# Norms that leave their rows scaled alone, with weight and offset applied as columns, in a four-layer fused kernel

### What does this kernel compute?

```python
# first block, i = 0, 1
hn = modulate(rms_norm(x, norm_tm_g[i]), sh_t, sc_t)
x = x + ga_t[:, None, :] * mixer(hn)               # rwkv7_mix for i = 0, dilated_attention_mix for i = 1
hn = modulate(rms_norm(x, norm_cm_g[i]), sh_c, sc_c)
x = x + ga_c[:, None, :] * hier_moe(hn, ...)       # 32 experts, top 2 inside the best of 4 groups
...
x = rms_norm(x, final_g)
# second block, i = 0, 1
mix = token_mixers(x, ...)
x = layer_norm(ALPHA * x + mix, ln1_g[i], ln1_b[i])
ffn = hierarchical_moe(x, ...)
ple = sigmoid(x @ w_ple_gate[i]) * (p[i] @ w_ple[i])
x = layer_norm(ALPHA * x + ffn + ple, ln2_g[i], ln2_b[i])
```

### What was edited?

The rest state of the tokens changes. A norm scales rows by their statistic alone, and weight and offset are applied as per-partition columns at the copy from PSUM to `k.xT`; `k.x` gets weight and offset (and, ahead of the norm after a mixer of the second block, the factor ALPHA) afterwards, on VectorE, while products run. Statistics are taken from the sums: the experts' PSUM sums begin with `x` (or ALPHA times `x`) by a matmul with the identity (or a diagonal of ALPHA) where they began with zeros, and `ple` is added to them by four matmuls after round 1, so that the residual additions go. In the first block the gate is multiplied into the experts' output at its move out of PSUM, both halves on VectorE. ScalarE scales the second tile, VectorE the first, and the transposes go tile by tile. The fillers are gone. The small loads of the first phase are split over several semaphores, and ten weight units (1 MB each) are asked for at the end of the recurrent mixer, before its last phase is done. Cut to its core:

```diff
...
+WHILE_FINISHING = 10
...
+            late = 2 if name in ("rwo", "first1") and len(k.slots) - k.starts["rwo"] < WHILE_FINISHING else None
+            pair = min(ring[::2], key=lambda at: (at == late, max(k.last[at:at + 2])))
...
+    small = (*b.early, *columns[2:])
+    n_early = 16 * len(small)
...
-                    vec.wait_ge(k.early_landed.sem, k.early_landed.at(n_early + 16))
+                    vec.wait_ge(k.lora_landed.sem, k.lora_landed.at(16))
...
-def keep_awake(k, pe, bank_, n):
-    for _ in range(n):
-        pe.matmul(k.ps[:, bank_, 0:P], k.ident[:, :], k.ident[:, :], start=True, stop=True)
...
-def add_gated(k, vec, link, which, scratch):
-    tmp = scratch.rearrange("p (t d) -> p t d", t=TILES)
-    link(vec.tensor_tensor(tmp, bank(k, 0, 4).rearrange("p (t d) -> p t d", t=TILES),
-                           k.gate_row[:, which:which + 1, :].to_broadcast([P, TILES, D]), MUL))
-    link(vec.tensor_tensor(k.x[:, :, :], k.x[:, :, :], tmp, ADD))
...
+        @block.sync
+        def _(sp):
+            for z in range(2):
+                reached(sp, k.output_copied[z], 2 * NB)
+                job_made(sp, "gate", z, NB - 1)
+            n = k.starts["rwo"] + WHILE_FINISHING
+            assert not {2, 3} & {at for at, _, _ in k.slots[k.starts["rwo"]:n]}
+            issue(k, sp, n)
...
-            pe.matmul(k.ps[:, b, :], zero, k.places[:, :], start=True, stop=True)
+            pe.matmul(k.ps[:, b, :], k.ident[:, :] if first else weigh, k.x[:, b // 2, (b % 2) * HALF:(b % 2 + 1) * HALF],
+                      start=True, stop=True)
...
-def gate_route_phase(k, i, name, ple):
+def gate_route_phase(k, i, name, ple, move, row, off):
...
             transposes(k, pe, k.x, K8, 0).then_inc(k.pe_done.sem, 1)
-            keep_awake(k, pe, 6, 7)
             pe.wait_ge(k.vec_done.sem, k.vec_done.at(1))
             pe.wait_ge(k.act_done.sem, k.act_done.at(1))
             r.logits(pe)
+            pe.wait_ge(k.act_done.sem, k.act_done.at(2))
             project_tokens(k, pe, range(n0, n0 + 4), k.xT, K8, D, 1, tile_done=k.tile_done,
                            ready=lambda u: r.ranks(pe) if u == 2 else None)
             r.start_sums(pe)
...
-            act.wait_ge(k.pe_done.sem, k.pe_done.at(1))
-            for s in range(K8 // 2, K8):
-                t = k.ps[:, s // 2, (s % 2) * T:(s % 2 + 1) * T]
-                k.act_chain.mark(act.activation(k.xT[:, s, :], t, ACT.Copy))
-            act.wait_ge(k.act_chain.sem, k.act_chain.n)
+            move_normed_act(k, act, 2, 0)
             act.sem_inc(k.act_done.sem, 1)
+            move(act)
+            act.sem_inc(k.act_done.sem, 1)
+            r.exponents(act)
+            act.wait_ge(k.vec_done.sem, k.vec_done.at(2))
             r.copy_rows(act)
-            r.exponents(act)
...
-            vec.wait_ge(k.pe_done.sem, k.pe_done.at(1))
-            for s in range(K8 // 2):
-                t = k.ps[:, s // 2, (s % 2) * T:(s % 2 + 1) * T]
-                k.vec_chain.mark(vec.tensor_copy(k.xT[:, s, :], t))
-            vec.wait_ge(k.vec_chain.sem, k.vec_chain.n)
+            move_normed_vec(k, vec, 2, 0)
+            vec.sem_inc(k.vec_done.sem, 1)
+            vec.wait_ge(k.rows_landed.sem, k.rows_landed.at(32))
+            for v, op in ((row, MUL), (off, ADD)):
+                k.vec_chain.link(vec, vec.tensor_tensor(k.x[:, :, :], k.x[:, :, :], v3(v, 1, D).to_broadcast([P, TILES, D]), op))
             vec.sem_inc(k.vec_done.sem, 1)
             r.choose(vec)
...
+                if q == 1 and extra is not None:
+                    for b in range(4):
+                        pe.matmul(k.ps[:, b, :], k.ident[:, :], extra[:, b // 2, (b % 2) * HALF:(b % 2 + 1) * HALF],
+                                  start=False, stop=True, skip_group_check=True)
...
-                wait_pair(act, k.out_half, q)
-                act.activation(out[:, 0:HALF], k.ps[:, 4, :], ACT.Copy).then_inc(k.out_moved0.sem, 1)
+                if i >= DEPTH:
+                    wait_pair(act, k.out_half, q)
+                    act.activation(out[:, 0:HALF], k.ps[:, 4, :], ACT.Copy).then_inc(k.out_moved0.sem, 1)
...
+                    wait_pair(vec, k.out_half, q)
+                    vec.tensor_tensor(out[:, 0:HALF], k.ps[:, 4, :], k.gate_row[:, 1, 0:HALF], MUL).then_inc(k.out_moved0.sem, 1)
                 vec.wait_ge(k.used_second, seconds_used(q))
-                vec.tensor_copy(out[:, HALF:D], k.ps[:, 5, :]).then_inc(k.out_moved1.sem, 1)
+                if i < DEPTH:
+                    ins = vec.tensor_tensor(out[:, HALF:D], k.ps[:, 5, :], k.gate_row[:, 1, HALF:D], MUL)
+                else:
+                    ins = vec.tensor_copy(out[:, HALF:D], k.ps[:, 5, :])
+                ins.then_inc(k.out_moved1.sem, 1)
...
-def moe_residual_phase(k, i):
+def moe_sums_phase(k):
     with k.nc.Block() as block:
         @block.vector
         def _(vec):
-            link = lambda ins: k.vec_chain.link(vec, ins)
-            add_gated(k, vec, link, 1, k.region[:, 0:TILES * D])
+            k.vec_chain.link(vec, vec.tensor_copy(k.x[:, 0], bank(k, 0, 2)))
+        @block.scalar
+        def _(act):
+            k.act_chain.link(act, act.activation(k.x[:, 1], bank(k, 2, 2), ACT.Copy))
...
+def turn_normed(k, pe, scaled):
+    for tile in range(TILES):
+        if tile == 0:
+            pe.wait_ge(k.vec_done.sem, k.vec_done.at(scaled))
+        else:
+            pe.wait_ge(k.act_done.sem, k.act_done.at(3))
+        for s in range(K8):
+            mm = pe.transpose(k.ps[:, 4 + s // 2, (s % 2) * T + tile * P:(s % 2) * T + (tile + 1) * P],
+                              k.x[:, tile, s:K8 * P:K8], k.ident[:, :])
+    mm.then_inc(k.pe_done.sem, 1)
...
+def move_normed_act(k, act, n, bank0):
+    act.wait_ge(k.columns_landed.sem, k.columns_landed.at(16 * n))
+    act.wait_ge(k.pe_done.sem, k.pe_done.at(1))
+    for s in range(K8 // 2, K8):
+        t = k.ps[:, bank0 + s // 2, (s % 2) * T:(s % 2 + 1) * T]
+        if n == 2:
+            ins = act.activation(k.xT[:, s, :], t, ACT.Identity, scale=k.scale_col[:, 0, s:s + 1], bias=k.scale_col[:, 1, s:s + 1])
+        else:
+            ins = act.activation(k.xT[:, s, :], t, ACT.Copy, scale=k.scale_col[:, 0, s:s + 1])
+        k.act_chain.mark(ins)
+    act.wait_ge(k.act_chain.sem, k.act_chain.n)
...
+def move_normed_vec(k, vec, n, bank0):
+    vec.wait_ge(k.columns_landed.sem, k.columns_landed.at(16 * n))
+    vec.wait_ge(k.pe_done.sem, k.pe_done.at(1))
+    for s in range(K8 // 2):
+        t = k.ps[:, bank0 + s // 2, (s % 2) * T:(s % 2 + 1) * T]
+        if n == 2:
+            ins = vec.tensor_scalar(k.xT[:, s, :], t, k.scale_col[:, 0, s:s + 1], k.scale_col[:, 1, s:s + 1], MUL, ADD)
...
+        @block.tensor
+        def _(pe):
+            turn_normed(k, pe, 3)
...
+            act.wait_ge(k.vec_done.sem, k.vec_done.at(2))
+            act.activation(k.x[:, 1], k.x[:, 1], ACT.Copy, scale=ss[:, 1:2]).then_inc(k.act_done.sem, 2)
+            move_normed_act(k, act, 1, 4)
...
             link(vec.reciprocal(ss, ss))
-            for tile in range(TILES):
-                link(vec.scalar_tensor_tensor(out=k.x[:, tile], in0=k.x[:, tile], scalar=ss[:, tile:tile + 1], in1=row,
-                                              op0=MUL, op1=MUL))
...
+            vec.sem_inc(k.vec_done.sem, 1)
+            link(vec.tensor_scalar(k.x[:, 0], k.x[:, 0], ss[:, 0:1], None, MUL))
+            vec.sem_inc(k.vec_done.sem, 1)
+            move_normed_vec(k, vec, 1, 4)
...
+            if features:
+                turn_normed(k, pe, 4)
...
-            if embed is not None:
-                embed.move(act)
+            if plain:
+                act.wait_ge(k.vec_done.sem, k.vec_done.at(3))
+                act.activation(k.x[:, 1], k.x[:, 1], ACT.Copy, scale=var[:, 1:2]).then_inc(k.act_done.sem, 1)
+            if features:
+                move_normed_act(k, act, 2, 4)
...
-                link(vec.scalar_tensor_tensor(out=k.x[:, tile], in0=k.x[:, tile], scalar=ALPHA, in1=bank(k, 2 * tile, 2),
-                                              op0=MUL, op1=ADD))
-                if extra is not None:
-                    link(vec.tensor_tensor(k.x[:, tile], k.x[:, tile], extra[:, tile], ADD))
+                if product is not None and tile == 1:
+                    link(vec.tensor_tensor(k.x[:, tile], k.x[:, tile], bank(k, 2 * tile, 2), ADD))
                 if tile == 1:
                     vec.sem_inc(k.vec_done.sem, 1)
-            link(vec.tensor_reduce(mean[:, 0:1], k.x[:, 0], X, ADD))
+            if product is not None:
+                link(vec.tensor_tensor_reduce(k.x[:, 0], k.x[:, 0], bank(k, 0, 2), 1.0, 0.0, ADD, ADD, mean[:, 0:1]))
+            else:
+                link(vec.tensor_reduce(mean[:, 0:1], sums(0), X, ADD))
...
+            if plain:
+                vec.sem_inc(k.vec_done.sem, 1)
+                link(vec.tensor_scalar(k.x[:, 0], k.x[:, 0], var[:, 0:1], None, MUL))
+            else:
```

(87 more changed lines are left out.)

69 lines of the change are left out of this document (39 added, 30 removed).

### Where does the old version spend its time?

How to read it: one execution, slowest core, us unless ns; L and a number is a source line. 1 busy time by engine, 2 the same in 40 slices (tenths; PEclk the granted TensorE clock), 3 DMA queues, 4 the chain that set the end, 5 groups by cost and what they waited for, 6 DMA issues and landing times. The chain is left out here.

```text
span 2517.1 us, 40277 instructions
## 1 busy us (share of the span) xinstructions
PE 2238.0 (89%) x17385; PEld 1325.6 (53%) x17385; DVE 858.6 (34%) x1697; ACT 419.2 (17%) x763; POOL 22.2 (1%) x114
## 2 busy tenths in 40 slices
PE   4979999679987999997998799999988799899986
PEld 3749888354435677664443345454443455454432
DVE  5875776631114021334111253132111352132112
ACT  1023432010000000221000123121000224021001
POOL 0000000000000000000000000000000000000000
PEclk7989999879998999997999899999999899999998
DMA  9900000679996665215999533466999433567995
GB/s 375 331 1 4 3 4 4 265 288 421 420 420 261 222 228 184 101 53 217 422 420 421 201 124 117 178 246 238 421 421 396 137 119 117 192 245 301 421 421 212
DMA packets 138913, 602.17 MB, mean 239 GB/s; under 512 B 33832, under 2 KB 36968, under 8 KB 83952
## 3 DMA queue, kind: packets, MB, share of 16 engines
q1 hardware_dynamic: 126480, 591.64, 59.9%
q10 hardware_dynamic: 12000, 7.88, 1.1%
q0 software_dynamic: 256, 0.02, 0.0%
HBM read 598.43 MB, written 1.05 MB: 238 GB/s over the span
## 5 line engine op out<-in xcount | busy, mean ns | idle before, releaser
L2334 PE MATMUL ps<-store 128*32 128x512 f32 (+1 forms) x2816 | 316.7, 602 | 36.6 <-DMA store<-in_w_exp_up 17.0
L2912 PE MATMUL ps<-store,x_features 128*128 128x512 f32 x704 | 319.8, 598 | 3.9 <-PEq L743 3.9
L2334 PEld LDWEIGHTS ps<-store 128*32 128x32 f32 x2816 | 88.5, 111 | 257.1 <-issue 257.1
L399 PE MATMUL ps<-store 128*128 128x512 f32 x480 | 213.2, 605 | 11.0 <-PEq L743 7.9
L2912 PEld LDWEIGHTS ps<-store,x_features 128*128 128x128 f32 x704 | 127.3, 190 | 135.6 <-issue 133.5
L2352 PE MATMUL ps<-store 128*32 128x512 f32 (+1 forms) x1408 | 160.2, 595 | 35.8 <-DVE store L2449 35.8
L2444 DVE TENSOR_TENSOR store<-ps,store 128x256 f32<-128x256 f32 x44 | 18.7, 425 | 481.3 <-ACT store L2396 481.3
L2292 PEld LDWEIGHTS ps<-store 128*128 128x128 f32 x1408 | 160.5, 192 | 40.3 <-issue 33.5
L2292 PE MATMUL ps<-store 128*128 128x128 f32 x1408 | 168.9, 277 | 3.1 <-DVE store L2423 3.1
L429 PE MATMUL ps<-x_features,store 128*128 128x256 f32 x768 | 166.8, 379 | 2.5 <-PEq L743 2.5
L2364 PE MATMUL ps<-store 128*128 128x512 f32 x352 | 163.0, 605 | 0.0
(11 more groups left out here) (414 smaller groups left out, 2295.6 us busy)
## 6 DMA issues: line engine op xcount, KB each, us to landing
store<-in_moe_w_gate SPq DMA_DIRECT2D x64, 1024.0 KB, 18.7
store<-in_moe_w_up SPq DMA_DIRECT2D x64, 1024.0 KB, 20.6
store<-in_moe_w_down SPq DMA_DIRECT2D x64, 1024.0 KB, 23.0
store<-in_w_exp_gate SPq DMA_DIRECT2D x64, 1024.0 KB, 19.3
store<-in_w_exp_up SPq DMA_DIRECT2D x64, 1024.0 KB, 20.6
store<-in_w_exp_down SPq DMA_DIRECT2D x64, 1024.0 KB, 23.2
store<-in_ada_w SPq DMA_DIRECT2D x48, 1024.0 KB, 13.4
store<-in_w_in SPq DMA_DIRECT2D x40, 1024.0 KB, 5.0
```

Of the source, the lines that this page charges most:

```text
L399: mm = pe.matmul(k.ps[:, set_ * 4 + tile * 2 + h, 0:n], xT[:, s, tile * P:(tile + 1) * P], w[:, kk, c0:c0 + n], start=(s == 0), stop=(s == ...
L2334: mm = pe.matmul(v3(k.ps[w * CAP:(w + 1) * CAP, 6, :], 2, F), xe[:, q % 2, s, w], both[:, :, s * F:(s + 1) * F], start=(s == 0), stop=(s = ...
L2912: mm = pe.matmul(k.ps[:, 2 * (j % 2) + tile, :], x, row[:, 0:HALF], start=(s_ == 0), stop=(s_ == K8 - 1))
```

### How long did it take before?

| | kernel before |
|---|---|
| median of 3 runs | 2524.53 us |
| the profiled execution's own time | 2518.88 us |
| its span in the trace | 2517.1 us |
| PE busy | 2238.0 us (89%), 17385 matmuls |
| DVE busy | 858.6 us (34%) |
| ACT busy | 419.2 us (17%) |
| DMA, mean over the span | 239 GB/s of 602.17 MB |
| mean granted TensorE clock | 0.957 |
| 560 to 760 us (first experts): PE busy per 20 us, DMA | 15.39 to 19.25 us, 415 to 424 GB/s |
| 540 to 560 us, just ahead of them | PE 18.50 us, DMA 29 GB/s |
| 1400 to 1420 us (final norm of the first block) | PE 5.74 us, DMA 118 GB/s, clock 0.66 |
| 1940 to 1960 us (norm between the layers of the second block) | PE 7.38 us, DMA 261 GB/s, clock 0.76 |
| 2500 us to the end | PE 0.00 us |

### Faster or slower?

The kernel now needs 1.0% less time.

The changed kernel took 2495.58 us, the median of four runs (2494.51 to 2503.74), beside 2524.67 us for the kernel before (2519.64 to 2526.64): a ratio of 0.9895, with a 95% interval from 0.9869 to 0.992, or 20 to 33 us less.

A forecast was written before the change was run, and what follows sets the result against it. PE was taken to bound the kernel (2238 of 2517 us busy), except at seams between phases where it waits for VectorE's norms. Gains of 35 us less 6 us of costs gave 29 us: 2495 us, range 2480 to 2512.

The forecast's parts named there:

- the last norm: Norm with the end of the kernel behind it: loses only the additions, 5 us less.
- Norms after the experts: Seams after first, second experts and between the two last layers: less VectorE work while PE stands, 3.4, about 5, 8 us.
- The two norms behind the mixers: Lose weighting, offset and one pass, 5 us each; give back about 1 us each for ple's earlier move: 8 us.
- 2 us of slower clock: Cost set against the gains: a lower granted clock without fillers, 2 us.
- The earlier loads at the end of the recurrent mixer: Loads asked for earlier shorten the wait of 12.1 us there and what precedes it: 5 us less.
- a wait of 12.1 us: Wait that the forecast placed at the end of the recurrent mixer, to be shortened by earlier loads.
- The opening: Start of the kernel: 1 us less.
- The eight matmuls that add ple: Cost set against the gains: about 0.5 us each, 4 us, partly in waits for weights.
- the loads would not take the gain back: Ahead of each experts phase the DMA engines idle (29 GB/s at 540 to 560 us); ring full either way.
- The feared costs: VectorE moving both output halves (22 rounds) or late weighting delays TensorE 1.5 us per round, 3 per router: 2535 us.

### Why was the prediction right, and where it was not?

The forecast was 2495 us with a range of 2480 to 2512; 2495.58 us was measured. The main cause of the outcome is the one it named: at each experts phase's end TensorE stood while one engine worked through residual and norm, and the change takes most of that work off. Counted from an experts phase's first round to the next transposes, the traces show 3.4, 5.8 and 7.4 us less, and with the 3.2 us of the last norm that is 19.8 us of the 22.5 between the two profiled executions. It is shown by undoing the parts: weight and offset back in the rows at two of these norms cost 7.6 us in the stretches that they touch, the residuals and ALPHA times x back behind the sums cost 8.1. The additions of ple (1.2 us each) weren't put back alone. Yet several terms of the sum missed, and they cancelled.

- Norms after the experts: forecast 3.4, 5 and 8 us, measured 3.4, 5.8 and 7.4. At the first the durations of the operations taken out and put in (two of 2.29 us against one of 1.22) give the measured 3.4, at the second they give 5.2. At the third the forecast's own terms add up to 9.1 us, and it wrote 8; less came because ScalarE's chain ends last there too, with VectorE idle 1.27 us for it. Part of the gain is lost again behind the transposes, a term that the forecast put at nothing there: after the shorter waits TensorE's first products run at a clock down to 0.50, and at the next transposes 4.2 of the 5.8 us and 5.4 of the 7.4 us are left.
- The last norm was given 5 us for four additions of 1.23 us; from the experts' last scatter to the end it fell only from 23.5 to 20.3 us, 3.2. The step that failed is that the norm there loses the additions and keeps the rest of its time, which left ScalarE out. ScalarE takes the other half of the statistics, and once VectorE's additions were gone its chain came last: two load issues (0.33 and 0.46 us), passes over the rows, and a table load of 1.28 us ahead of the square root, with VectorE idle 1.27 us for it. The Trainium skill, page "ScalarE: Activation LUTs", section "What ACT_TABLE_LOAD costs", gives about 1283 ns for the load; the trace agrees with 1.28 us.
- The two norms behind the mixers were given 4 us each, and each lost 0.6 instead. This is the largest miss, some 9 us, for which the forecast had set 2 us of slower clock aside. VectorE's work did shrink, and the transposes start 3.3 us earlier. Then the ple product, not the norm, sets their start, with TensorE only 0.8 us idle ahead of them. Behind them each copy with weight and offset takes longer (1.90 us for four, where plain copies took 1.42), and the idle time of 2.2 us has no fillers, after which the granted clock is 0.5 for about 7 us. The router and the gate's product up to the ranks' matmuls take 20.7 us in place of 17.4. With eight fillers in each of two places and ple's copy moved back the clock stays at 1.00 and the stretch is 1.8 us shorter, shorter than before the change as well (53.2 against 54.4). So the 2 us for the clock were too little: 3.3 us were lost in each of the two places.
- The earlier loads at the end of the recurrent mixer were given 5 us, for shortening a wait of 12.1 us there, and the stretch did lose 4.3. But the reason was wrong twice. The wait of 12.1 us stands behind the first experts and is the one that the removed residual shortens; the transposes behind this mixer's residual wait 2.5 us before and after. And half of the conditions' column sums had been moved ahead of the norm, which the forecast doesn't name. With all sums back in the norm VectorE waited 5.15 us for them in place of 1.35: they are worth 3.8 us. The loads are worth 2.0 to 2.1 us where the residual's product takes 27.70 us. In the profiled execution of the changed kernel it took 29.40 us, at a lower clock near its start, and the loads brought 0.4 there. They took 11 us of waiting from VectorE, which then waited 10.7 us for TensorE.
- The opening was given 1 us and brought 3.0. VectorE had waited for all small loads ahead of a cast of the token positions. With that wait put back the next layer starts 5.0 us later.
- The eight matmuls that add ple were given 4 us. They take 0.9 us each and not 0.5, which is 3.6 us in each of two places. In the third experts it hardly showed: the phase took 219.8 us against 219.6, and the waits for weights fell from 8.4 to 4.8 us. In the fourth the phase lost 2.7 us, but not to these matmuls: with fillers back behind the mixers, and the matmuls still in, its scatters took 200.61 us, where the kernel before has 200.65, the changed one 203.34 and its five variants without fillers 203.27 to 203.57. In the changed kernel the clock is at 0.50 behind the last wait for weights (the first layer that starts at 2439.3 us takes 9.95 us and not 7.07), and no wait is left that could take this up; with fillers the slow round is the one before, and the wait behind it is 3.2 us shorter. An instruction in a phase that waits for transfers is paid out of these waits, as the forecast said. So is a slow clock, as long as a wait follows.
- That the loads would not take the gain back was right: transfers still slacken around the start of each experts phase (213, 12, 77 and 106 GB/s in a stretch of 20 us there, where the full rate is 420), and the waits for weights became fewer, 33.7 us before and 25.9 after.
- The feared costs are zero. With the gate's multiplication in the first block's rounds and without it, a phase takes 216.20 us from its first layer to its last scatter. And the late weighting of the rows (4.62 us on VectorE, ahead of the router's choice) holds nothing up: TensorE is busy without a break from the router's first matmul to the start of the sums.

In sum: too much was expected behind the mixers (by 7 us net of the clock's 2) and from the last norm (2), too little from the opening (2), and 4 us were set against the matmuls of ple where the two phases lost 2.9 (1); the profiled executions are 22.5 us apart where 29 were forecast, and the medians 29.1. With an interval of 20 to 33 us for the difference, the closeness of 2495 to 2495.58 is partly luck. So is part of the 22.5 us: the same unchanged product took 22.54 us twice before and 20.84 twice after, and both times occur in kernels with the same code there.

### What carries over to other kernels?

At a seam where the busiest engine waits for a chain on another, add up the chain's rows, but do it for every engine that takes part: when the longest is cut, the next (ScalarE's table load, a product that was hidden) sets the end, and the gain stops there. A wait that vanishes from one engine is worth only what that engine was behind (11 us of waiting were worth 2 here); ask what it will wait for next. When a chain behind TensorE gets shorter, fillers in its gaps still have to be weighed: gaps of 0.8 and 2.2 us cost 3.3 us of slow matmuls afterwards. And before two traces are compared over a stretch, compare a product that is the same in both: 27.70 and 29.40 us for the same 64 matmul records hid what two edits were worth.

### What was not expected of the hardware?

Behind the mixers the drop of the clock comes after the gap, not in it. TensorE was idle for 0.8 us (to 1663.54) and 2.18 us (to 1667.74), ran the first matmuls of the router at a granted clock of 1.00, and only behind 1670 us had 0.50, until 1677 us, while it was busy without a break. Six kernels without fillers in this place (the changed one and five variants) show the same stretch at 54.95 to 54.97 us or at 56.55 to 56.57 us, with nothing between, and each of them shows the same length at both places: where the drop begins relative to the work decides which. In the shorter form (the changed kernel, for one) it begins 2.4 to 2.7 us behind the router's first matmul and lasts 7 us, in the longer one 0.2 to 0.5 us behind it and lasts 10 us. The Trainium skill, page "TensorE: Matmul & The Clock Gate", Part 1, says that the transition point differs from run to run; the two lengths would fit this, but each trace here is of another kernel, so no run here shows it for one and the same.
